# One projection group spread chunk by chunk over the slots behind it, in a one-core decoder trunk

## What was changed

The loop over whole groups ends one group earlier, so `N_SLOTS` falls from 78 to 76. The third share is then done in slots 76 to 83: chunk n in slot 76+n, its first column half ahead of part 3 and its second ahead of part 6 of the slot, that is ahead of the slot's transposes (part 5) and of its value product (part 7). VectorE adds chunk n to the residual in slot 77+n. The step "sb" of the last quarter's first half (sample rows into the input of the fourth share) goes from part 7 of slot 82 to part 3 of slot 84. The work itself is the same.

```diff
--- before.py
+++ after.py
@@ -273,7 +273,7 @@
 ENTRY = {e: i for i, e in enumerate(ODD)}
 
 SLOT0 = (0, 18, 38, 58)
-N_SLOTS = 2 * (len(ODD) - 1)
+N_SLOTS = 2 * (len(ODD) - 2)
 N_TAIL = 89
 
 
@@ -325,7 +325,7 @@
         for u in range(N_UNITS):
             at[N_UNITS * qd + u] = places[u]
         first, last = places[N_HALF - 1], places[-1]
-        turned[qd, 0] = (first[0] + 1, 3) if qd < 3 else (first[0], 7)
+        turned[qd, 0] = (first[0] + 1, 3) if qd < 3 else (first[0] + 2, 3)
         turned[qd, 1] = (last[0] + 1, 3)
     return at, turned
 
@@ -1563,7 +1563,7 @@
                 for part in (1, 3):
                     for kind, qd, x in SMALL_AT.get((z, part), ()):
                         small_out(kind, qd, x)
-                if z % 2 == 0 and z < N_SLOTS:
+                if z % 2 == 0 and z <= N_SLOTS:
                     split_odd(z // 2)
                 if z == 0:
                     rms(2)
@@ -2374,7 +2374,9 @@
                 if z < N_SLOTS and ODD[z // 2][0] == "o":
                     for n in range(4):
                         add_out1(z // 2, 4 * (z % 2) + n)
-                if z % 2 == 0 and z < N_SLOTS:
+                if 0 < z - N_SLOTS <= KC:
+                    add_out1(len(ODD) - 2, z - N_SLOTS - 1)
+                if z % 2 == 0 and z <= N_SLOTS:
                     split_odd(z // 2)
                 if z == 0:
                     inverse_rms(2)
@@ -3044,10 +3046,30 @@
                     if i == 0 and c == 0:
                         stats(2)
 
-            for i in range(len(ODD) - 1):
+            def out_chunk(n, h):
+
+                i = len(ODD) - 2
+                G = G0["odd"] + i
+                hi, lo = out1_view(w_hi, G % 2), out1_view(w_lo, G % 2)
+                if h:
+                    pe.wait_ge(half_drained, HALVES_MIX + chunk0(i) - chunk0(0) + n)
+                else:
+                    pe.wait_ge(drained, chunk0(i) + n - 1)
+                for k in range(2):
+                    for w, x in ((hi, b1_hi), (lo, b1_hi), (hi, b1_lo)):
+                        m = nc.tensor.matmul(gb[:, turning_bank(i, n, h), 0:HALF], w[:, k, n * P:(n + 1) * P],
+                                             x[:, k, h * HALF:(h + 1) * HALF], start=k == 0 and w is hi and x is b1_hi,
+                                             stop=k == 1 and x is b1_lo)
+                m.then_inc(mm_done if h else mm_half, 1)
+
+            for i in range(len(ODD) - 2):
                 odd_group(i)
+            pe.wait_ge(w_lo_done, G0["odd"] + len(ODD) - 1)
+            pe.wait_ge(small_done, max(NTH["mg", 2, 1], NTH["sb", 2, 1]) + 1)
             for z in range(N_SLOTS, N_TAIL):
                 for part in range(8):
+                    if z - N_SLOTS < KC and part in (3, 6):
+                        out_chunk(z - N_SLOTS, part // 6)
                     beside(z, part)
             odd_group(len(ODD) - 1)
             mlp(1, 3)
```

## The computation

```python
proj = h @ w_in                                   # layer 1, odd_mixer
for gi, (window, dil) in enumerate(((128, 1), (512, 4), (2048, 16))):
    o, lse = window_attn_prompt(q, k, v, dil, slopes, None)   # samples: window_attn_sample, over a cache
    outs.append(o); lses.append(lse)
wts = softmax(stack(lses), axis=0)
o = sum(wts[..., None] * stack(outs), axis=0)
x = x + o.reshape(bsz, t_len, DIL_Q) @ w_out      # output projection of layer 1
x = x + square(relu(rmsnorm(x) @ w_up)) @ w_down
```

## Where the time went without the edit

| | |
|---|---|
| median of 3 runs | 2304.59 us (2299.68 to 2312.1) |
| profiled execution | 2305.35 us, span 2303.6 us |
| TensorE matmul busy | 2171.5 us, 94% |
| VectorE busy | 1341.2 us, 58% |
| ScalarE busy | 753.9 us, 33% |
| granted TensorE clock, mean | 0.971 |
| chain that ended last | PE 71%, DVE 12%, issue 9%, ACT 5% |

### One profiled run, no edit

How to read it: one execution, slowest core, us unless ns; L and a number is a source line. 1 busy time by engine, 2 the same in 40 slices (tenths; PEclk the granted TensorE clock), 3 DMA queues, 4 the chain that set the end, 5 groups by cost and what they waited for, 6 DMA issues and landing times.

```text
span 2303.6 us, 41834 instructions
## 1 busy us (share of the span) xinstructions
PE 2171.5 (94%) x17582; PEld 2051.3 (89%) x17582; DVE 1341.2 (58%) x2068; ACT 753.9 (33%) x1430; POOL 420.9 (18%) x338
## 2 busy tenths in 40 slices
PE   8988999988899999999999999999999789999997
PEld 7988778877789999999999988988988669999997
DVE  5786667655655655546557556466566556344353
ACT  4322445554443312212323423323322333121121
POOL 1000111111121111110046344155145200000000
PEclk9999999979999999999999999999999889999998
DMA  5334455555459889998557577467468627777774
GB/s 177 144 140 148 149 174 163 159 173 177 144 198 310 312 304 311 314 306 286 204 158 223 150 227 228 148 182 241 135 181 259 217 83 256 255 270 253 270 263 171
DMA packets 308064, 487.45 MB, mean 212 GB/s; under 512 B 49440, under 2 KB 285584, under 8 KB 304544
## 3 DMA queue, kind: packets, MB, share of 16 engines
q1 hardware_dynamic: 284528, 273.25, 38.2%
q10 hardware_dynamic: 12416, 178.70, 21.5%
q0 software_dynamic: 10944, 32.98, 4.4%
HBM read 450.01 MB, written 212.05 MB: 287 GB/s over the span
## 4 chain that ended last, share of the span: by engine, by line
PE 71%; DVE 12%; issue 9%; ACT 5%; POOL 1%; SPq 1%; ACTq 0%; DMA 0%; DVEq 0%; POOLq 0%
PE gp L2469 33%; PE gp L3038 17%; PE gp L2614 5%; PE gp L2824 3%; DVE cacc L1697 2%; PE mp L2917 2%; PE mp L2988 1%; POOL at_f L3104 1%; DVE sc_t L2272 1%; PE mp L2896 1%; ACT w_hi L1091 1%; PE mp L2885 1%; PE mp L2557 1%; DVE decay L1796 1%; DVE cacc L1694 1%
## 5 line engine op out<-in xcount | busy, mean ns | idle before, releaser
L3038 PE MATMUL gp<-a_hi,w_hi 128*128 128x272 f32 x1152 | 347.5, 303 | 2.0 <-DVE q_t L2197 2.0
L3038 PE MATMUL gp<-a_lo,w_hi 128*128 128x272 f32 x1152 | 332.6, 290 | 0.0
L3038 PE MATMUL gp<-a_hi,w_lo 128*128 128x272 f32 x1152 | 331.1, 289 | 0.0
L2469 PE MATMUL gp<-a_hi,w_hi 128*128 128x272 f32 x1456 | 305.1, 291 | 23.5 <-DVE cin L1686 12.4
L2469 PE MATMUL gp<-a_lo,w_hi 128*128 128x272 f32 x1456 | 301.8, 289 | 0.0
L2469 PE MATMUL gp<-a_hi,w_lo 128*128 128x272 f32 x1456 | 300.7, 288 | 0.0
L2469 PEld LDWEIGHTS gp<-a_hi,w_hi 128*128 128x128 f32 x1456 | 230.9, 189 | 27.8 <-DVE cin L1686 14.2
L3038 PEld LDWEIGHTS gp<-a_hi,w_hi 128*128 128x128 f32 x1152 | 217.4, 189 | 25.5 <-issue 22.2
L2469 PEld LDWEIGHTS gp<-a_hi,w_lo 128*128 128x128 f32 x1456 | 229.3, 189 | 0.0
L2469 PEld LDWEIGHTS gp<-a_lo,w_hi 128*128 128x128 f32 x1456 | 227.8, 189 | 0.0
L3038 PEld LDWEIGHTS gp<-a_hi,w_lo 128*128 128x128 f32 x1152 | 218.1, 190 | 0.0
(11 more groups left out here) (404 smaller groups left out, 4356.8 us busy)
## 6 DMA issues: line engine op xcount, KB each, us to landing
out_dil_ks<-in_dil_k ACTq DMA_DIRECT2D x32, 2044.0 KB
out_dil_vs<-in_dil_v ACTq DMA_DIRECT2D x32, 2044.0 KB
w_raw<-in_odd_w_in SPq DMA_DIRECT2D x36, 1024.0 KB, 7.3
vs<-in_dil_v SPq DMA_DIRECT2D x67, 512.0 KB, 4.6
w_raw<-in_w_up SPq DMA_DIRECT2D x32, 1024.0 KB, 8.1
w_raw<-in_w_down SPq DMA_DIRECT2D x32, 1024.0 KB, 7.9
w_raw<-in_even_w_in SPq DMA_DIRECT2D x25, 1024.0 KB, 7.6
uk<-in_dil_k SPq DMA_DIRECT2D x32, 512.0 KB, 8.1
```

The costliest lines, as they stand in the source:

```text
L2469: m = nc.tensor.matmul(gp[:, c, h, 0:HALF], w[:, sl, k, c * P:(c + 1) * P], x[:, k, h * HALF:(h + 1) * HALF], start=n < 2, stop=n >= 46)
L3038: m = nc.tensor.matmul(out, w[:, k, n * P:(n + 1) * P], x[:, k, h * HALF:(h + 1) * HALF], start=k == 0 and j == 0, stop=k == last_k and j ...
```

## Expected

The prediction took the wait for the last sample scores' load, not TensorE, as the limit from slot 78 on. Chunks moved behind it cost 6.5 plus 4.5, together 11 us, half hidden: +5.5 us, so 2310 us, range 2301 to 2318.

## Measured

Run time stayed within half a per cent, up by 0.31%.

The changed kernel took 2312.99 us (median of 20 runs) against 2302.94 us for the kernel before (20 runs). The ratio is 1.0031, with a 95% interval of 1.0020 to 1.0042: slower by about 7.1 us (4.6 to 9.7 us).

A forecast was written before the change was run, and what follows sets the result against it.

The forecast's parts named there:

- The score load comes when it came: On the SP queue, the last four score loads end one unbroken series and land at about 1832 us, as before.
- Ahead of it the chunks were free: Before the change, all eight chunks of the third share ran ahead of the score wait, hidden under the loads.
- 5.5 chunks behind it, 11 us of TensorE: Slots 78 to 83: 5.5 chunks move behind the score wait and cost TensorE 11 us; about 2.5 stay hidden.
- The 2.5 chunks near half clock: Slots 78 to 80: at about 2.7 us a chunk near half clock, these cost TensorE about 6.5 us.
- the three at full clock: Slots 81 to 83: three chunks at about 1.5 us each cost TensorE about 4.5 us.
- Half of it hidden: Halves ahead of transposes and value products, where TensorE waits for ScalarE: half of the 11 us vanishes, leaving +5.5 us.
- something that the prediction had half seen: Slot 78: VectorE's add of chunk 1 stands behind the score wait; the slot holds chunk 2's second half; no separate size.
- The other side that was named: VectorE's score sums, delayed by eight adds, hold the loads; scores land some 10 us earlier, about 2297 us; no own chance.

## Afterwards

### Why the prediction was right

The time fell inside the range and on the forecast side: 5.5 us slower was forecast, 7.1 us (4.6 to 9.7) was measured, and the median of 2312.99 us lies between 2301 and 2318. The main cause is that 5.5 of the third share's eight chunks moved from a stretch in which TensorE had nothing to lose to one in which it is the engine that all wait for (37.8 of 40.6 us of the chain of waits there are TensorE's, against 22.4 of 34.7 in the kernel before); the stretch from the arrival of the last sample scores to the merge factors grew from 34.67 to 40.58 us.

**The score load comes when it came.** The prediction took the queue of loads alone to set the arrival of the last sample scores, whatever TensorE does. Right: they arrived at 1832.38 us before and 1832.46 us after, and the four loads stand behind fifteen loads of cached values in one queue. Issued behind ten of them, they came 7 to 9 us earlier, counted from the last drain of the weight group ahead of the third share: they then took 4.3 us from the first issue to the arrival, where they had taken 10.1 us in the kernel before. The Trainium skill, page "DMA: Bandwidth & Descriptors", section "Queues, rings and completion order", says that each DMA engine takes the descriptors of a ring in ring order; the traces agree, with those 7 to 9 us.

**Ahead of it the chunks were free.** The prediction put the chunks ahead of the arrival at no cost. Right, and shown: with 80 of the share's 96 matmuls left out of the kernel before, it took as long (1.0007, 0.9991 to 1.0024), and VectorE's wait for the scores grew from 11.4 to 15.7 us in their stead.

**5.5 chunks behind it, 11 us of TensorE.** Right in the count and in the sum: eleven half chunks stood there in the changed kernel's chain, 11.33 us. The two parts of the sum missed in opposite directions. The 2.5 chunks near half clock, priced at 6.5 us, took 5.83, because the clock rose sooner than in the kernel before (0.88 from 1840 to 1850 us, not 0.63); the three at full clock, priced at 4.5 us, took 5.50, since a half chunk took mostly 0.94 us in the chain and not 0.75. With the same 80 matmuls left out of the changed kernel the stretch fell from 40.58 to 37.09 us.

**Half of it hidden.** The prediction let half of the 11 us vanish in TensorE's waits for ScalarE. The sum came out (5.5 forecast, 5.9 in the stretch), but partly by luck, out of two terms that were both missed. With VectorE's add put ahead of its wait for the scores, five chunks were left behind the arrival, 9.63 us in the chain, and the stretch was 37.99 us, 3.3 above the kernel before: two thirds did not lengthen it, not half. Much of that was hidden in waits, as forecast: ScalarE, VectorE and issue together fell from 12.3 us of the stretch's chain to 3.7. But the prediction had no term for the clock, and it was higher with the chunks there: 0.90 over this kernel's stretch, against 0.78 in the kernel before, so the attention work around them ran faster. How the two share the 6.3 us that were saved, no run separates. The other 2.6 us came from something that the prediction had half seen. It said that chunk 2's second half would be held by an add standing behind VectorE's wait for the scores, but not what else that held: TensorE's program has slot 78's score product behind the half chunk, so that was held too. In the kernel before that product ran ahead of the arrival; in the changed one it ran at 1835.89 to 1837.90 us, and the value product began at 1837.90 instead of 1835.04 us.

**What else the change moved.** The change also moves eight adds of VectorE and the later sample step, which the prediction's sum leaves out. With 80 of the share's matmuls left out of the changed kernel and the add ahead of the wait for the scores, the time was the kernel before's (1.0008, 0.9989 to 1.0026), which excludes a cost of these two of more than some 6 us. The stretch was 36.46 us, 1.8 above the kernel before and 2.8 above it with the same matmuls left out; leftover matmuls of the share take 2.5 us of its chain, no add stands in it, and TensorE's part of the sample step takes as long as before (0.94 and 0.96 us). So no cost of theirs shows in the trace, though one under 3 us is not excluded.

**The other side that was named.** This was that VectorE's score sums, delayed by the adds, hold the loads, so that the scores land some 10 us earlier after the change. Not so in either kernel, where the queue had value loads to issue until the last score loads. It became so only when the score loads were put behind ten of the value loads, and the queue stood for 6.2 us until the scores were stored. Even there the new order's scores came only 1.0 us earlier than the old order's (25.9 and 26.8 us after the last drain of the group ahead).

Open: the intervals of the times (about 0.15 to 0.2% each way) are as wide as the single terms; the split of the 5.9 us into 2.6 and 3.3, and all that is said here of chains and clocks, rests on one profile of each kernel.

### What to carry to other kernels

Before work is spread out to fill gaps, ask which gap it fills now. The matmuls that stood here ahead of a long wait for a transfer cost nothing that the times show, and with 11.33 us of them moved behind the wait the stretch grew by 5.9 us, a part of that through a score product that was held up; the rest fitted into shorter waits or was made good by a higher clock. Where an engine in order must wait for a drain, look at what stands behind that drain on the draining engine, and at what stands behind the waiting instruction on its own engine: one add behind a wait for a load held half a chunk and, behind it, a score product that needed neither. The cheaper cure for such a gap is to look at what ends it: four small loads behind fifteen large ones in one queue came 7 us earlier when they were issued behind ten, and the kernel before took 4.4 us less (0.2 to 8.8).

### What the runs showed of the hardware

With work taken away from TensorE its clock was lower. With 80 matmuls fewer, the changed kernel's granted clock was 0.53 in the 19 us from 1797.35 us (TensorE busy for 11.44 us), where the full one had 0.76 in the 19 us from 1798.46 us; both stretches begin 34.0 us ahead of the arrival of the scores (in the kernel before it was 0.91, and 0.75 with the 80 matmuls left out):

```profile
1797.35:1816.35 19.00, 11.44 (x54) 9.59 (x54) 9.43 (x10) 8.07 (x20) 4.61 (x5) 0.53 0.86 257
```

```profile
1798.46:1817.46 19.00, 12.51 (x79) 11.45 (x79) 10.20 (x13) 7.29 (x17) 4.62 (x5) 0.76 0.86 253
```

At 0.50, which is the 1.2 GHz level, eight value matmuls took 1.97 us, at 1.00 they took 1.10 us. So a kernel with work left out can give back less than that work cost; by how much is not shown, since no run holds the clock fixed. The Trainium skill, page "TensorE: Matmul & The Clock Gate", section "Part 1: The HAM clock gate", says that the array's slow clock is its state at rest and that activity releases it; the traces agree, with 0.50 from 1825 to 1840 us in both kernels, around the wait for the scores.
